# Half units of dense products placed ahead of the prompt score steps in the attention rounds of a hybrid decoder step

## The chip, the cores and the metric

The kernel runs on one core of one Trainium2 chip. The metric is the device time of one execution in microseconds (us). Everything is float32; the dense products are made of three products each (high half times high half, high times low, low times high), so each weight tile costs three matmuls per half of the columns.

## The reference

One decoder layer is computed for 512 prompt tokens and for 8 sampled sequences of 8 new tokens with a paged cache of 2048 positions each. What matters here is the attention, which is differential: two softmaxes per head are subtracted.

```python
def probs(qh, kh):
    s = jnp.einsum('bqhd,bkhd->bhqk', qh, kh).astype(jnp.float32) * scale
    return jax.nn.softmax(jnp.where(mask, s, -jnp.inf), axis=-1)

w = probs(q[..., :DH_B], k[..., :DH_B]) - lam * probs(q[..., DH_B:], k[..., DH_B:])
return jnp.einsum('bhqk,bkhe->bqhe', w.astype(v.dtype), v)
```

The prompt attends to itself in blocks of 128 queries (block g sees the first (g+1) x 128 keys). Each sampled sequence attends to its 16 pages of 128 cached positions and to its own 8 new tokens. Beside it, a gated mixer needs two more dense projections (u and va) per head, and after it come the output projection and a feed-forward block.

## The kernel before

The engines are programmed by hand. Each engine has its own list of instructions and runs it in the written order; semaphores tie the lists together. Nothing reorders them.

The stage of the change is the eight attention rounds (from about 336 us to 791 us). A round j handles prompt head j and sampled sequence j, and fills in the dense products of the projections va and u of head j. On TensorE (PE) a round is the function `batch(j)` at L1914. Its steps, with the short names used in this text:

- **k0 to k3**, `k_pages(g)` (L1925): scores of the sampled sequence against four cached key pages, 16 row entries in the trace. It waits until the pages have landed. Pages lie in eight slots; k0 and k2 share slots 0 to 3, k1 and k3 share slots 4 to 7, so the loads for k2 can be issued only when k0 has used its pages. SyncE (SP) issues them (L567).
- **p0 to p3**, `p_scores(g)` (L1948, L1949): prompt scores of query block g for both halves of the head, into PSUM banks 6 and 7. Step g waits until ScalarE (ACT) has made the exponentials of step g-1 out of the same banks (`pexp_done`).
- **H0 to H7**, `half_unit(n)` (L413 to L415): half of one weight unit of the dense products, 24 matmuls of 288 columns into banks 0 and 1. They depend on nothing of the attention, except that H0 needs banks 0 and 1 emptied of u (`u_evac`) and H4 needs them emptied of va (`va_evac`).
- **w0 to w3**, `w_turn(g)` (L1962): transposes of the prompt weights of block g. **s0 to s3**, `s_turn(g)` (L1975): transposes of the exponentials of the sampled scores. s1 waits until VectorE (DVE) has copied w1 out of its bank (`wT_copied`).
- **v0 to v3**, `v_pages(g)` (L1989): products with four value pages. v0 also waits for the exponentials of p3.

What ACT does in a round, in this order: for g = 0, 1, 2: `copy_scores(g)` (L822, after k of the same number), then `p_exp(g)` (L831 and L834, after DVE's `p_max(g)`; the second exponential also waits for `combine(g-1)` of DVE); then a weight load and `w_split_hi` (L393); then `copy_scores(3)`, `s_exp(0)`, `s_exp(1)` (L839), `p_exp(3)`, the other `s_exp`.

What DVE does in a round, in this order:

```python
p_max(0); s_max(0); p_max(1); s_max(1); combine(0)
p_max(2); s_max(2); combine(1); copy_wT(0); s_max(3)
# maximum of all sampled scores -> nmx_ready
p_max(3); combine(2); copy_wT(1); copy_sT(0)
```

(the calls of L1389 to L1411, written on fewer lines). `p_max(g)` (L1383 to L1387) adds the mask, takes the maximum and the scaled negative of it; `combine(g)` (L1354 to L1357) makes the prompt weights from the two exponentials; `s_max(g)` (L1362) needs `copy_scores(g)`; `copy_wT(g)` is L1371.

Of the kernel before, what the change touches and what calls it, by code (L numbers as in the profile page):

```python
# [160 lines left out]
def build(nc, xT, wstream, kpages, vpages, state, ptab, consts, lams, wsT, wblk, bs,  # L161
# [239 lines left out]
    def unit_mm(bank, base, c, hi, lo, k0, nk, first, last, col=0, per=0, j=0, k_sem=None):  # L401

        te.wait_ge(w_lo, base + c + 1 + (per * j if per else 0))
        slot = c % HL
        for kt in range(nk):
            if k_sem is not None:
                te.wait_ge(k_sem, k0 + kt + 1)
            whk = wh[:, slot, col + kt * P:col + (kt + 1) * P]
            wlk = wl[:, slot, col + kt * P:col + (kt + 1) * P]
            a0, z0 = first and kt == 0, last and kt == nk - 1  # L410
            for n in range(2):
                hn, ln = hi[:, k0 + kt, n * TH:(n + 1) * TH], lo[:, k0 + kt, n * TH:(n + 1) * TH]
                te.matmul(pb[:, bank + n, 0:TH], whk, hn, start=a0, stop=False)  # L413
                te.matmul(pb[:, bank + n, 0:TH], whk, ln, start=False, stop=False)  # L414
                m = te.matmul(pb[:, bank + n, 0:TH], wlk, hn, start=False, stop=z0)  # L415
        return m
# [42 lines left out]
    def wait_past(eng, sem_, n):  # L459

        if type(n) is not int or n > 0:
            eng.wait_ge(sem_, n)
# [1406 lines left out]
    def _(pe):  # L1869
# [44 lines left out]
        def batch(j):  # L1914
            def half_unit(n):

                m = unit_mm(0, U_HEADS, n // 2, xh, xl, 4 * n % KD, 4, n % 4 == 0, n % 4 == 3,
                            col=n % 2 * 4 * P, per=4, j=j)
                if n % 2:
                    m.then_inc(w_used, 1)  # L1920

            def scores(out, h, rhs):

                r = 32 * (h // 2)
                return te.matmul(out[r:r + 32], qb[:, h, :], rhs, start=(h % 2 == 0), stop=(h % 2 == 1))  # L1925

            def k_pages(g_):

                slot = 4 * (g_ % 2)
                wait_past(pe, s["st_copied"], 4 * j + max(0, g_ - 1))  # L1930
                if g_ < 2:
                    wait_past(pe, s["ao_sample"] if g_ else s["ao_prompt"], j)
                for i in range(0, 4, 2):
                    pe.wait_ge(pg_landed[(slot + i) // 2], 128 * j + 32 * (g_ // 2 + 1))
                for y in range(2):
                    for h in range(y, H, 2):
                        m = scores(pb[:, 2 + g_ % 2, :], h, pg[:, slot:slot + 4, h * P:(h + 1) * P])
                m.then_inc(pg_used, 4)

            def p_scores(g_):  # L1940

                n = (g_ + 1) * P
                if g_ == 0:
                    pe.wait_ge(hq_landed, 32 * j + 32)
                    wait_past(pe, s["b_done"], j)
                    wait_past(pe, s["osb_ready"], j)
                wait_past(pe, s["pexp_done"], 8 * j + 2 * g_)
                te.matmul(pb[:, 6, 0:n], qT[0:DH, g_ * P:n], kT[0:DH, 0:n], start=True, stop=True)  # L1948
                te.matmul(pb[:, 7, 0:n], qT[DH:P, g_ * P:n], kT[DH:P, 0:n], start=True, stop=True  # L1949
                          ).then_inc(s["pscore_ready"], 1)  # L1950

            def w_turn(g_):

                bank = 4 + (g_ % 2 if g_ < 2 else 1 - g_ % 2)
                o = g_ * (g_ + 1) // 2 * P
                pe.wait_ge(s["pw_done"], 4 * j + g_ + 1)
                if g_ < 2:
                    wait_past(pe, s["ssd_done"], j)
                else:
                    pe.wait_ge(s["sT_copied"], 5 * j + 2 + g_)  # L1960
                for kb in range(g_ + 1):
                    m = te.transpose(pb[:, bank, kb * P:(kb + 1) * P], W[:, o + kb * P:o + (kb + 1) * P],  # L1962
                                     ident[:])
                m.then_inc(s["wT_ready"], 1)

            def s_turn(g_):

                pe.wait_ge(s["sexp"], 5 * j + g_ + 1)
                if g_ < 2:
                    pe.wait_ge(s["wT_copied"], 4 * j + g_ + 1)  # L1970
                else:
                    pe.wait_ge(s["sT_copied"], 5 * j + g_ - 1)
                for i in range(4):
                    o = SEQ * g_ + i * P
                    m = te.transpose(pb[:, 4 + g_ % 2, i * P:(i + 1) * P], S[:, o:o + P], ident[:])  # L1975
                m.then_inc(s["sT_ready"], 1)
# [20 lines left out]
            wait_past(pe, s["u_evac"], j)  # L1997
            half_unit(0)
            k_pages(1)
            p_scores(1)  # L2000
            half_unit(1)
            k_pages(2)
            p_scores(2)
            w_turn(0)
            half_unit(2)
            k_pages(3)

            pe.wait_ge(s["st_copied"], 4 * j + 3)
            for y in range(2):
                for h in range(y, H, 2):  # L2010
                    m = scores(pb[:, 2, 0:DT], h, knew[:, h, :])
            m.then_inc(s["snew_ready"], 1)
            p_scores(3)
            w_turn(1)
            half_unit(3)
            s_turn(0)
            s_turn(1)
            v_pages(0)
# [61 lines left out]
            te.matmul(pb[:, 4, 0:NS], ones[:], osq[:], start=True, stop=True).then_inc(s["sss_ready"], 1)  # L2080

        batch(0)
        with pe.Fori(1, DB) as j:
            batch(j)
# [248 lines left out]
```

## Time and profile before

| | |
|---|---|
| time, median of 3 runs | 2616.36 us (2612.36 to 2616.38) |
| the profiled execution: its own time | 2614.37 us |
| the profiled execution: span from first to last instruction | 2612.4 us |
| PE busy | 2532.2 us, 97% of the span |
| the eight attention rounds | 335.6 us to 791 us |
| mean granted TensorE clock | 0.992 |

Read the busy share with care: it is an average over stages, and in the attention rounds the DMA engines are almost as full as PE. The rounds must be read from waits and from the order of single steps.

### The profile page before, as it was taken

Reading aid. Unit: us, or ns where it says so; the run is one execution under the profiler, and the core shown is the slowest. Engines: PE = TensorE matmul, PEld = TensorE weight load, DVE = VectorE, ACT = ScalarE, POOL = GpSimd, SP = SyncE. Lnnn points to the kernel's source line nnn. Section 1 sums busy time; section 2 is a strip of 40 time slices with the busy share of each in tenths; the row PEclk is TensorE's granted clock in tenths of the full one; section 3 lists DMA queues with packets and bytes.
Section 4 is the critical chain, followed back from the end, with each engine's and each line's share of the span. In section 5 each row is a group of like instructions: output and inputs, shape, how many; then the busy total and the mean of one; then the engine's idle time right before and its main releaser. Section 6 shows DMA issues by size and latency. Waiting matters only on the chain.

```text
span 2612.4 us, 49600 instructions
## 1 busy us (share of the span) xinstructions
PE 2532.2 (97%) x19608; PEld 2417.1 (93%) x19608; DVE 1463.4 (56%) x2100; ACT 1015.6 (39%) x1478; POOL 731.4 (28%) x547
## 2 busy tenths in 40 slices
PE   7999999999999999899999999999999999999997
PEld 7999977777778998799999999999999999999997
DVE  5000144455445468988888888888888302131347
ACT  5211134444435454444444444444444222222342
POOL 3433322122126500111111111111111433335774
PEclk9999999999999999999999999999999999999998
DMA  4433599999996563233333333333334442424654
GB/s 168 123 103 124 155 337 343 370 368 364 363 357 235 186 198 113 92 110 111 111 110 105 105 104 107 111 107 111 111 110 143 139 135 83 160 81 131 223 155 153
DMA packets 147369, 445.05 MB, mean 170 GB/s; under 512 B 17216, under 2 KB 39232, under 8 KB 145536
## 3 DMA queue, kind: packets, MB, share of 16 engines
q1 hardware_dynamic: 130608, 413.26, 47.0%
q10 hardware_dynamic: 15024, 24.70, 2.6%
q0 software_dynamic: 1568, 4.72, 0.4%
q8 instruction: 121, 1.98, 0.3%
q14 instruction: 48, 0.39, 0.0%
HBM read 406.05 MB, written 36.33 MB: 169 GB/s over the span
## 4 chain that ended last, share of the span: by engine, by line
PE 87%; DVE 4%; DMA 3%; issue 2%; SPq 1%; ACT 1%; POOL 1%; ACTq 0%; DVEq 0%; POOLq 0%
PE pb L2195 12%; PE pb L2197 12%; PE pb L2196 12%; PE pb L2221 7%; PE pb L2224 7%; PE pb L2223 7%; PE pb L413 5%; PE pb L415 5%; PE pb L414 5%; PE pb L2109 3%; PE pb L2111 3%; PE pb L2110 3%; PE pb L1989 2%; DMA pg<-in_kpages 2%; PE pb L1925 1%
## 5 line engine op out<-in xcount | busy, mean ns | idle before, releaser
L2195 PE MATMUL pb<-reg,uh 128*128 128x288 f32 x2408 | 712.8, 296 | 13.9 <-DVE ul L1642 5.2
L2197 PE MATMUL pb<-reg,ul 128*128 128x288 f32 x2408 | 711.6, 296 | 0.0
L2196 PE MATMUL pb<-reg,uh 128*128 128x288 f32 x2408 | 707.8, 294 | 0.0
L1041 ACT ACTIVATE uh<-ua 128x1024 fp32r<-128x1024 f32 x301 | 318.0, 1057 | 435.8 <-PE pb L2197 201.5
L2195 PEld LDWEIGHTS pb<-reg,uh 128*128 128x128 f32 x2408 | 452.4, 188 | 15.6 <-issue 9.5
L2196 PEld LDWEIGHTS pb<-reg,uh 128*128 128x128 f32 x2408 | 455.2, 189 | 0.0
L2197 PEld LDWEIGHTS pb<-reg,ul 128*128 128x128 f32 x2408 | 453.4, 188 | 0.0
L1642 DVE TENSOR_TENSOR ul<-ua,uh 128x1024 fp32r<-128x1024 f32 x301 | 367.4, 1221 | 103.7 <-ACT uh L1041 103.6
L413 PE MATMUL pb<-xh,wh 128*128 128x288 f32 x1280 | 386.7, 302 | 15.1 <-DVE xl L1286 10.1
L414 PE MATMUL pb<-xl,wh 128*128 128x288 f32 x1280 | 378.9, 296 | 0.0
L415 PE MATMUL pb<-xh,wl 128*128 128x288 f32 x1280 | 378.1, 295 | 0.0
L1265 POOL TENSOR_TENSOR ul<-ua,uh 128x1024 fp32r<-128x1024 f32 x120 | 291.9, 2440 | 288.4 <-ACT uh L1125 287.5
L398 POOL TENSOR_TENSOR wl<-wraw,wh 128x1024 fp32r<-128x1024 f32 x80 | 191.3, 2392 | 488.3 <-ACT wh L393 488.3
L2221 PE MATMUL pb<-xl,uh 128*128 128x288 f32 x1024 | 303.4, 296 | 4.0 <-POOL ul L1265 4.0
L2223 PE MATMUL pb<-xh,uh 128*128 128x288 f32 x1024 | 302.4, 295 | 0.0
L2224 PE MATMUL pb<-xl,ul 128*128 128x288 f32 x1024 | 301.9, 295 | 0.0
L1246 POOL COPY hs<-ub 128x2 f32<-128x2 f32 x88 | 52.8, 600 | 790.9 <-DVE ub L1703 631.5
L413 PEld LDWEIGHTS pb<-xh,wh 128*128 128x128 f32 x1280 | 241.8, 189 | 26.6 <-issue 23.1
L1125 ACT ACTIVATE uh<-ua 128x1024 fp32r<-128x1024 f32 x120 | 127.0, 1059 | 353.2 <-PE pb L2224 334.3
L415 PEld LDWEIGHTS pb<-xh,wl 128*128 128x128 f32 x1280 | 242.3, 189 | 0.0
L414 PEld LDWEIGHTS pb<-xl,wh 128*128 128x128 f32 x1280 | 242.0, 189 | 0.1
L393 ACT ACTIVATE wh<-wraw 128x1024 fp32r<-128x1024 f32 x80 | 84.7, 1059 | 312.9 <-PE pb L415 297.2
(254 smaller groups left out, 4363.7 us busy)
## 6 DMA issues: line engine op xcount, KB each, us to landing
ua<-in_wstream SPq DMA_DIRECT2D x292, 512.0 KB, 3.8
pg<-in_kpages SPq DMA_DIRECT2D x128, 512.0 KB, 5.8
pg<-in_vpages SPq DMA_DIRECT2D x128, 512.0 KB, 5.9
wraw<-in_wstream SPq DMA_DIRECT2D x82, 512.0 KB, 3.6
wraw<-in_wstream ACTq DMA_DIRECT2D x32, 512.0 KB, 6.4
wmore<-in_wstream SPq DMA_DIRECT2D x30, 512.0 KB, 4.0
g_d<-gv SPq DMA_DIRECT2D x44, 288.0 KB, 2.1
xh<-g_d SPq DMA_DIRECT2D x8, 1152.0 KB, 9.8
```

Source lines behind the costliest of these rows:

```text
L413: te.matmul(pb[:, bank + n, 0:TH], whk, hn, start=a0, stop=False)
L414: te.matmul(pb[:, bank + n, 0:TH], whk, ln, start=False, stop=False)
L415: m = te.matmul(pb[:, bank + n, 0:TH], wlk, hn, start=False, stop=z0)
L1041: sc.activation(uh[q % SLOTS][:], ua[src][:], ACT.Copy).then_inc(u_hi, 1)
L1265: pl.tensor_tensor(ul[dn_slot(q)][:], ua[DN_RAW[q % 4]][:], uh[dn_slot(q)][:].bitcast(F32), ALU.subtract).then_inc(u_lo, 1)
L1642: v.tensor_tensor(ul[q % SLOTS][:], ua[src][:], uh[q % SLOTS][:].bitcast(F32), ALU.subtract).then_inc(u_lo, 1)
L2195: te.matmul(out, whk, xhk, start=opens and k == 0, stop=False, skip_group_check=again)
L2196: te.matmul(out, whk, xlk, start=False, stop=False, skip_group_check=again)
L2197: m = te.matmul(out, wlk, xhk, start=False, stop=k == HK - 1, skip_group_check=again)
L2221: te.matmul(pb[:, b_ + n, 0:TH], whk, gh_[:, k, n * TH:(n + 1) * TH], start=r == r0 and kk == 0, stop=False)
L2223: te.matmul(pb[:, b_ + n, 0:TH], whk, gl_[:, k, n * TH:(n + 1) * TH], start=False, stop=False)
L2224: m = te.matmul(pb[:, b_ + n, 0:TH], wlk, gh_[:, k, n * TH:(n + 1) * TH], start=False, stop=r == r1 - 1 and kk == GRP - 1)
```

## The change

The change moves steps of the PE list within a round and nothing else. H1 comes ahead of p1 (it was behind it), H2 comes ahead of p2 (it was behind p2 and w0), H3 comes ahead of p3 (it was behind p3 and w1). Between k3 and p2 no half unit is left, and none between w1 and s0. The lists of DVE, ACT, POOL and SP are the same as before.

```diff
             wait_past(pe, s["u_evac"], j)
             half_unit(0)
             k_pages(1)
+            half_unit(1)
             p_scores(1)
-            half_unit(1)
             k_pages(2)
+            half_unit(2)
             p_scores(2)
             w_turn(0)
-            half_unit(2)
             k_pages(3)
 
             pe.wait_ge(s["st_copied"], 4 * j + 3)
@@ -2010,9 +2010,9 @@
                 for h in range(y, H, 2):
                     m = scores(pb[:, 2, 0:DT], h, knew[:, h, :])
             m.then_inc(s["snew_ready"], 1)
+            half_unit(3)
             p_scores(3)
             w_turn(1)
-            half_unit(3)
             s_turn(0)
             s_turn(1)
             v_pages(0)
```

PE's list around p2 before, from k2 (the first row) to k3 (the last). L1948 and L1949 with 384 columns are p2, L1962 is w0, the rows of L413 to L415 are H2:

```order
L1925 MATMUL pb<-pg,qb 32x512 x8
L1948 MATMUL pb<-kT,qT 128x384
L1949 MATMUL pb<-kT,qT 128x384
L1962 MATMUL pb<-ident,W 128x128
L413 MATMUL pb<-xh,wh 128x288
L414 MATMUL pb<-xl,wh 128x288
L415 MATMUL pb<-xh,wl 128x288
...
L1925 MATMUL pb<-pg,qb 32x512 x8
```

The same place after the change:

```order
L1925 MATMUL pb<-pg,qb 32x512 x8
L413 MATMUL pb<-xh,wh 128x288
L414 MATMUL pb<-xl,wh 128x288
L415 MATMUL pb<-xh,wl 128x288
...
L1948 MATMUL pb<-kT,qT 128x384
L1949 MATMUL pb<-kT,qT 128x384
L1962 MATMUL pb<-ident,W 128x128
L1925 MATMUL pb<-pg,qb 32x512 x8
```

p2 and w0 now stand behind the 24 matmuls of H2; k3 has the same work ahead of it as before.

PE's list from the new tokens' scores (first row) to v0 (last row) before. L1948 and L1949 with 512 columns are p3, L1962 is w1, then comes H3, then s0 and s1 (L1975, four transposes each):

```order
L1925 MATMUL pb<-knew,qb 32x8 x8
L1948 MATMUL pb<-kT,qT 128x512
L1949 MATMUL pb<-kT,qT 128x512
L1962 MATMUL pb<-ident,W 128x128 x2
L413 MATMUL pb<-xh,wh 128x288
L414 MATMUL pb<-xl,wh 128x288
L415 MATMUL pb<-xh,wl 128x288
...
L1975 MATMUL pb<-ident,S 128x128 x8
L1989 MATMUL pb<-pg,S 32x256 x16
```

The same place after the change:

```order
L1925 MATMUL pb<-knew,qb 32x8 x8
L413 MATMUL pb<-xh,wh 128x288
L414 MATMUL pb<-xl,wh 128x288
L415 MATMUL pb<-xh,wl 128x288
...
L1948 MATMUL pb<-kT,qT 128x512
L1949 MATMUL pb<-kT,qT 128x512
L1962 MATMUL pb<-ident,W 128x128 x2
L1975 MATMUL pb<-ident,S 128x128 x8
L1989 MATMUL pb<-pg,S 32x256 x16
```

H3 has gone from the place ahead of s0 to the place ahead of p3; s0 and s1 now follow p3 and w1 directly.

## Rows read from the trace of the kernel before

**Rows 1.** The page: span and number of instructions.
```profile
span 2612.4 us, 49600 instructions
```

**Rows 2.** PE's waits, 337 to 790 us: total us, times, longest.
```profile
PE pb L1948 <- ACT E L834: 6.1, 7, 0.9
PE pb L1975 <- DVE wT L1371: 4.9, 8, 0.6
PE pb L1925 <- DMA pg<-in_kpages: 4.7, 8, 1.4
```

**Rows 3.** Windows, 500 to 550: last three columns clock, DMA share, GB/s.
```profile
500.00:550.00 50.00, 48.45 (x441) 36.03 (x433) 26.20 (x63) 22.63 (x45) 11.58 (x9) 1.00 0.97 365
```

**Rows 4.** Timeline of PE, round 4: start, duration, step, [idle before, releaser].
```profile
506.55 1.92 PE L1925 MATMUL pb<-pg,qb 128*32 128x512 f32 x16
...
515.01 0.48 PE L1948 MATMUL pb<-kT,qT 64*128 64x256 f32 x1 [0.87 <-ACT E L834]
...
519.09 1.92 PE L1925 MATMUL pb<-pg,qb 128*32 128x512 f32 x16
...
520.94 0.59 PE L1948 MATMUL pb<-kT,qT 64*128 64x384 f32 x1
...
521.87 0.38 PE L413 MATMUL pb<-xh,wh 128*128 128x288 f32 x1
...
525.24 1.92 PE L1925 MATMUL pb<-pg,qb 128*32 128x512 f32 x16
...
527.19 0.69 PE L1948 MATMUL pb<-kT,qT 64*128 64x512 f32 x1
...
531.72 0.60 PE L1975 MATMUL pb<-ident,S 128*128 128x128 f32 x4
532.94 0.63 PE L1975 MATMUL pb<-ident,S 128*128 128x128 f32 x4 [0.62 <-DVE wT L1371]
```

**Rows 5.** Timeline of DVE, the same round.
```profile
521.91 0.43 DVE L1383 TENSOR_TENSOR pb<-pb,maskd 128x256 f32<-128x256 f32 x1 [3.14 <-PE pb L1949]
...
527.86 0.69 DVE L1362 TENSOR_REDUCE mx<-S 128x1 f32<-128x512 f32 x1 [2.26 <-ACT S L822]
...
529.11 0.42 DVE L1383 TENSOR_TENSOR pb<-pb,maskd 128x256 f32<-128x256 f32 x1
...
532.37 0.42 DVE L1371 COPY wT<-pb 128x256 f32<-128x256 f32 x1
```

**Rows 6.** Timeline of ACT, the same round.
```profile
525.43 0.58 ACT L834 ACTIVATE E<-pb,pneg 128x384 f32<-128x384 f32 x1 [1.09 <-DVE W L1357]
...
527.23 0.60 ACT L822 ACTIVATE S<-pb 128x512 f32<-128x512 f32 x1
```

**Rows 7.** Timeline of PE, rounds 1 and 2: p2 and s1 of each.
```profile
349.35 0.59 PE L1948 MATMUL pb<-kT,qT 64*128 64x384 f32 x1
...
362.07 0.63 PE L1975 MATMUL pb<-ident,S 128*128 128x128 f32 x4 [0.52 <-DVE wT L1371]
...
407.62 0.59 PE L1948 MATMUL pb<-kT,qT 64*128 64x384 f32 x1
...
419.96 0.63 PE L1975 MATMUL pb<-ident,S 128*128 128x128 f32 x4 [0.61 <-DVE wT L1371]
```

**Rows 8.** Timeline of SP, then DMA issues 512.48 to 512.84: last number us to landing.
```profile
512.78 0.34 SPq L567 DMA_DIRECT2D pg<-in_kpages  x1
...
pg<-in_kpages SPq DMA_DIRECT2D x1, 512.0 KB, 6.2
```

**Rows 9.** Timeline of PE, two later gaps; then the windows right behind them.
```profile
1072.70 0.37 PE L2195 MATMUL pb<-reg,uh 128*128 128x288 f32 x1 [3.48 <-DVE u L1692]
...
2026.19 0.37 PE L2221 MATMUL pb<-xl,uh 128*128 128x288 f32 x1 [2.66 <-POOL ul L1265]
...
1072.50:1076.00 3.50, 3.29 (x25) 3.33 (x26) 3.02 (x13) 1.47 (x4) 0.67 (x5) 1.00 0.93 296
2026.50:2030.00 3.50, 3.50 (x17) 3.50 (x16) 1.52 (x5) 1.48 (x2) 0.35 (x1) 0.51 1.01 396
```

## The prediction

> **What bounds the kernel now.** The profiled execution took 2614.37 us for a span of 2612.4 us [rows 1]; the median of the runs shown is 2616.36, 2 us higher, and I reckon from the profiled one. The page says that TensorE (PE) is busy nearly throughout, but the change touches only the attention rounds, so I read that stage by itself. First the waits of PE between 337 and 790 us [rows 2]: only three kinds. A score step waits for ACT's exponential (6.1 us in 7 times), the second transpose step s1 waits for DVE's copy of w1 (4.9 us, 8 times, 0.6 at most), and key steps wait for their pages (4.7 us, 8 times). That is 15.7 us over eight rounds of about 57 us: PE's list sets the pace. Then the windows [rows 3]: in 50 us of this stage PE is busy for 48.45, and the DMA engines for 0.97 of the time at 365 GB/s. Both are near full, so whatever PE gains may be met by a page that hasn't landed, while a loss of PE's is met by nothing. Last the timelines of round 4 on PE, DVE and ACT [rows 4 to 6], which show which chain ends at each wait.
>
> **The cost of a half unit.** H2 starts at 521.87 and k3 behind it at 525.24 [rows 4]: 3.37 us. No half unit is added or removed, no other engine's list changes. So PE's work is the same, and the price lies wholly in waits that appear or go.
>
> **H1 ahead of p1: a wait goes, another takes its place.** Before, p1 starts at 515.01 after 0.87 us of idleness, since ACT is not done with the exponentials of p0 [rows 4]. Placed behind H1, p1 comes 3.37 us of work later and finds them done. The wait of 6.1 us in all [rows 2] goes. But then k2 comes sooner, at 518.2 instead of 519.09, and it needs its fourth page. That page can't be asked for earlier, because its slot is freed by k0, which doesn't move. SP issues it at 512.78 and it lands 6.2 us later, at 518.98 [rows 8]. So k2 gains 519.09 - 518.98 = 0.1 us. The eight page waits of before are six at k2 and two at k3 (rounds 1 and 2) [rows 2]: in rounds 3 and 4 k2 waits for no page before, in the other six it does, and there it gains nothing. I take 2 x 0.1 = 0.2 us. The bound on the other side is all of the 6.1.
>
> By the Trainium skill (DMA: Bandwidth & Descriptors, Anatomy of one DMA) a transfer takes about 2.0 us plus its bytes over 436 GB/s, an estimate of 3.2 us for a page of 512 KB. By that the page would be there by 516.0, k2 would not wait, and the sum below would be some 5.9 us lower. The row above shows 6.2 us under this stage's load, and I go by the row.
>
> **H2 ahead of p2: a chain starts later.** p2 started at 520.94, right behind k2, and s1 started at 532.94, 12.00 us later [rows 4]. Between the two lies a chain over DVE and ACT with hardly a pause: p_max(2) of DVE starts at 521.91 when p2 is there [rows 5]; ACT's second exponential starts at 525.43, when DVE has made the weights of block 1; behind it comes the weight split, and only then copy_scores(3) at 527.23 [rows 6]; s_max(3) waits for that and starts at 527.86; p_max(3) starts at 529.11, combine(2) follows, and copy_wT(1) starts at 532.37 [rows 5]; s1 has waited 0.62 us for it. p3, which starts at 527.19, is not what p_max(3) waits for: p3 and w1 are both over when H3 starts, 3.37 us before s0 at 531.72, so at 528.35.
>
> Now H2 stands ahead of p2, so p2 starts at 524.31, and everything in the chain starts 3.37 us later: copy_scores(3) at 530.60, p_max(3) at 532.48, s1 at 536.31. k3 itself doesn't move, since its work ahead is the same, so in rounds 3 to 8 nothing else is late.
>
> **H3 ahead of p3: the cover is gone.** Before, PE filled that chain with 12.00 - 0.62 = 11.38 us of work, H2 and H3 among it. H2 is now ahead of the chain's start, so 11.38 - 3.37 = 8.01 us of work remain for a chain of 12.00: PE idles 3.99 us instead of 0.62, which is 3.37 more. Where H3 stands within this stretch makes no difference, if p3 behind it is early enough: it is over by 528.35 + 3.37 = 531.72, and p_max(3) comes at 532.48. So moving H3 costs nothing beside H2's move; alone it would delay p_max(3) by up to 531.72 - 529.11 = 2.6 us. It only puts the idle time next to s0 and s1, in a stretch from 531.7 to 536.3 that holds nothing but the 0.60 us of s0. Everything behind s1 (v0, the exponentials of p3, va's evacuation, H4) hangs on the same chain and shifts with it. Nothing later in the round gives it back: no other wait of PE stands there [rows 2], and the next k0 follows directly.
>
> **The sum.** Rounds 3 to 8: 6 x 3.37 = 20.2 us. In rounds 1 and 2, k3 was late for its pages before, and part of the delay is hidden by that. There the new s1 is the old p2 start plus 3.37 plus 12.00: 349.35 + 15.37 = 364.72 against 362.07, that is 2.65; and 407.62 + 15.37 = 422.99 against 419.96, that is 3.03 [rows 7]. Together 25.9, less the 0.2 of k2: 25.7 us.
>
> **The clock.** The new idle stretch is long. Two gaps from other stages show what can come of one [rows 9]: behind 2.66 us of idleness at 2026.19 the granted clock is 0.51, the level of 1.2 GHz, for about 3.5 us, with 17 matmuls in it; behind 3.48 us at 1072.70 it stays at 1.00, with 25 matmuls in the same time. So it falls at some gaps and not at others. A fall costs 3.5 x (1 - 17/25) = 1.1 us. Mine is 3.99 us idle in two parts, one ahead of s0 and one behind it; each is longer than most waits of the rounds now, of which none is over 1.4 us and none made the clock fall [rows 2, 3], and together they are longer than those gaps. Bounds: none of 8 rounds, 0; or all 8, 9 us, and twice that if falls last double. I take every second round: 4 x 1.1 = 4.4 us. In all 25.7 + 4.4 = 30.1, so 2614.4 + 30.1 = 2644.5; I say 2645.
>
> **The rivals.**
> (a) Forecast, 2645, with 0 to 9 us for the clock: 2640 to 2649, and 2 us of spread between runs on top. Chance 0.76.
> (b) The page for k2 lands sooner than in the trace and the wait at p1 is truly saved: 2644.5 - 5.9 = 2639. Against it: six of eight rounds already waited for a page. Chance 0.05. This is also the time that the rule on transfers, named above, would give.
> (c) The chain is shorter when it starts later, because ACT's split, exponential and copy find their inputs earlier or DVE has less queued: if only p3's own delay of 2.6 us counts, 8 x 2.6 = 21 us, with no fall of the clock 2635. Against it: the chain has no long pause. Chance 0.06.
> (d) The clock falls in nearly every round, and for long: 25.7 + 18 = 43.7, 2658. Chance 0.09.
> (e) Faster. The one mechanism is the wait at p1, with the price of 6.1 us saved, 2608. It needs a chain from p2 to s1 that fits under the 8.01 us of work that PE has left; it is 12.00 now, and I see 4 us nowhere in it. Chance 0.02.
> (f) The DMA engines set the pace in both kernels and PE's waits only change their names: 2614, no change. For it: a share of 0.97. Against it: page waits are 4.7 us in eight rounds, and pages are asked for only when PE frees a slot, so a later PE makes later pages. Chance 0.02.
>
> **How the numbers follow.** The time is (a)'s. The range takes (a) with its clock bounds, (b), and the upper part of (c), up to the single falls in all rounds and the spread: 2635 to 2656. Faster and slower begin at 0.2%, some 5 us, about what this kernel's measurement can tell: (e) is faster, (f) is same, all others are slower: 0.02, 0.02, 0.96.
>
> **What would show it.** In the profile after: PE's wait at p1 for ACT is gone; page waits at k2 stand in all rounds, near 0.8 to 1 us more each in those that waited before; the waits at s0 and s1 sum to about 4 us a round; p2 to s1 is still 12.0 us; a round is some 3.4 us longer than before; the granted clock falls in some rounds right behind s1. The prediction is wrong if p2 to s1 shrinks towards 8 or 9 us, if a step that I hold for covered (p3, or the exponential that it waits for) becomes the late one, or if the half clock reaches into more than the first matmuls behind each stretch.

## The result, and the profile after

The changed kernel takes 2649.8 us (median of 4 runs, 2647.4 to 2652.9) against 2616.3 us before. The ratio on record, which is not the quotient of these two medians (1.0128), is 1.0135, with a 95% interval of 1.0122 to 1.0147. The profiled execution took 2649.4 us for a span of 2647.6 us. The attention rounds, 455.5 us before (335.6 to 791.1), are 490.6 us now (336.5 to 827.1). That is 35.1 of the 35.2 us by which the span grew, so the rest of the kernel adds nothing in sum.

PE's waits in the rounds after the change (total us, times, longest), the answer to [rows 2]:

```profile
PE pb L1975 <- DVE wT L1371: 17.4, 8, 2.2
PE pb L1925 <- DMA pg<-in_kpages: 9.0, 8, 1.6
PE pb L1975 <- ACT S L839: 8.1, 8, 1.1
```

The wait for ACT at p1 (6.1 us) is gone. The waits for pages have doubled from 4.7 to 9.0, at k2 they have grown by 5.4, while the two at k3, 1.05 us, are gone; and s0 and s1 together wait 25.5 us where s1 alone waited 4.9. In all the waits went from 15.7 to 34.5 us.

Round 4 on PE after the change (start, duration, step, idle before and its releaser), to be laid beside [rows 4]:

```profile
530.80 0.48 PE L1948 MATMUL pb<-kT,qT 64*128 64x256 f32 x1
...
532.68 1.93 PE L1925 MATMUL pb<-pg,qb 128*32 128x512 f32 x16 [1.18 <-DMA pg<-in_kpages]
...
537.92 0.59 PE L1948 MATMUL pb<-kT,qT 64*128 64x384 f32 x1
...
539.03 1.92 PE L1925 MATMUL pb<-pg,qb 128*32 128x512 f32 x16
...
544.38 0.69 PE L1948 MATMUL pb<-kT,qT 64*128 64x512 f32 x1
...
546.98 0.66 PE L1975 MATMUL pb<-ident,S 128*128 128x128 f32 x4 [1.10 <-ACT S L839]
549.82 1.09 PE L1975 MATMUL pb<-ident,S 128*128 128x128 f32 x4 [2.18 <-DVE wT L1371]
550.84 3.02 PE L1989 MATMUL pb<-pg,S 128*32 128x256 f32 x32
```

From p2 to s1 it is 549.82 - 537.92 = 11.90 us, as before (12.00). p1 waits for nothing, and k2 right behind it waits 1.18 us for its page. The last row is v0, the 32 matmuls with value pages: 3.02 us, where an undisturbed one takes 1.93. The windows say why (last three columns: clock, DMA share, GB/s; rounds 1, 4 and 8):

```profile
365.60:369.00 3.40, 3.40 (x32) 1.70 (x34) 3.01 (x7) 3.37 (x9) 0.48 (x1) 0.53 0.95 301
...
549.90:553.30 3.40, 3.40 (x32) 1.83 (x36) 3.19 (x7) 2.83 (x9) 0.00 (x0) 0.53 0.81 275
...
795.70:799.10 3.40, 3.40 (x32) 1.83 (x36) 3.14 (x7) 3.38 (x10) 0.48 (x1) 0.54 0.79 264
```

The granted clock is at half, the level of 1.2 GHz, for about 3.4 us behind the idle stretch in each of the eight rounds. Before the change it stayed at full in all of them up to 791 us.

The groups of v0 to v3 and of s0 to s3 over the rounds (busy us, mean ns, idle before). Before:

```profile
L1989 PE MATMUL pb<-pg,S 128*32 128x256 f32 x1024 | 61.9, 382 | 0.4
...
L1975 PE MATMUL pb<-ident,S 128*128 128x128 f32 x128 | 18.1, 274 | 4.9 <-DVE wT L1371 4.9
```

After:

```profile
L1989 PE MATMUL pb<-pg,S 128*32 128x256 f32 x1024 | 70.6, 423 | 0.0
...
L1975 PE MATMUL pb<-ident,S 128*128 128x128 f32 x128 | 22.2, 314 | 25.5 <-DVE wT L1371 17.4 <-ACT S L839 8.1
```

So the 35.1 us are 34.5 - 15.7 = 18.8 of waits, 8.7 + 4.1 = 12.8 of the same matmuls and transposes taking longer, and 3.5 of the rest.

### The profile page after: what moved, and what is told of

Read it like the earlier page. It is cut to its first block, busy times and chain, and to the rows that moved or that the text cites. A ratio compares the mean times of both kernels' runs of the same rounds, so it can differ in the third digit from the quotient of the medians.

```text
span 2647.6 us, 49600 instructions
## 1 busy us (share of the span) xinstructions
PE 2550.2 (96%) x19608; PEld 2424.6 (92%) x19608; DVE 1461.4 (55%) x2100; ACT 1013.5 (38%) x1478; POOL 730.8 (28%) x547
## 3 DMA queue, kind: packets, MB, share of 16 engines
q8 instruction: 121, 1.98, 0.3%
## 4 chain that ended last, share of the span: by engine, by line
PE 86%; DVE 6%; DMA 3%; issue 3%; SPq 1%; ACT 1%; POOL 1%; ACTq 0%; DVEq 0%; POOLq 0%
PE pb L2195 12%; PE pb L2197 12%; PE pb L2196 11%; PE pb L2221 7%; PE pb L2224 7%; PE pb L2223 7%; PE pb L413 5%; PE pb L415 5%; PE pb L414 5%; PE pb L1989 3%; PE pb L2109 3%; PE pb L2111 3%; PE pb L2110 3%; DMA pg<-in_kpages 2%; PE pb L1925 1%
## 5 line engine op out<-in xcount | busy, mean ns | idle before, releaser
L413 PE MATMUL pb<-xh,wh 128*128 128x288 f32 x1280 | 387.7, 303 | 15.1 <-DVE xl L1286 10.2
L415 PE MATMUL pb<-xh,wl 128*128 128x288 f32 x1280 | 378.4, 296 | 0.0
L398 POOL TENSOR_TENSOR wl<-wraw,wh 128x1024 fp32r<-128x1024 f32 x80 | 191.1, 2389 | 524.3 <-ACT wh L393 524.3
L413 PEld LDWEIGHTS pb<-xh,wh 128*128 128x128 f32 x1280 | 241.8, 189 | 37.3 <-issue 33.9
L1246 POOL COPY hs<-ub 128x2 f32<-128x2 f32 x88 | 52.7, 599 | 791.1 <-DVE ub L1703 631.6
L415 PEld LDWEIGHTS pb<-xh,wl 128*128 128x128 f32 x1280 | 242.9, 190 | 0.0
```

## The experiments

Every time is a median, beside runs of the kernel before on the same chip (2613.7 to 2614.5 us in these sessions); ratios are to those runs, with their 95% interval. Where two changed kernels are compared, a difference under some 4 us lies within their intervals, and the traces must say more. "The clock fell" means that the granted clock went to half, for 3.4 us if nothing else is said.

**H1 alone moved ahead of p1.**

```diff
             k_pages(1)
+            half_unit(1)
             p_scores(1)
-            half_unit(1)
```

> The kernel before with H1 alone ahead of p1. Theory (the wait at p1 is only passed on): p1 is no longer waited for, but comes 2.4 us later in round 4, and between the starts of p1 and p2 lie at least 4.4 us of DVE and ACT (the exponentials of p1), with only k2 on PE between them. So a wait appears at p2, up to 1.0 us, or at k2 for its page, and s1 shifts with p2. Worked out per round from the start of k0 (p2 no earlier than 15.3 us behind it): about +5 us in all, 2621, no fall of the clock. Rival 1 (the wait at p1 is saved, 6.1 us): 2610. Rival 2 (pages alone decide): 2616.

Measured: 2618.8 us, ratio 1.0016 (1.0007 to 1.0025), that is 4 us slower. PE's waits in the rounds:

```profile
PE pb L1925 <- DMA pg<-in_kpages: 9.7, 8, 1.9
PE pb L1975 <- DVE wT L1371: 4.9, 8, 0.6
PE pb L1948 <- ACT E L834: 4.6, 7, 1.0
```

The wait for ACT of the third row is no longer p1's but p2's, and the page waits have doubled. A wait of 6.1 us at one step became 4.6 us at the next but one and 5.0 us more for pages between the two. Nothing was saved. I had expected no fall of the clock; it fell once in the eight rounds, behind a page wait of 1.86 us in round 5.

**H2 alone moved ahead of p2 and w0.**

```diff
             k_pages(2)
+            half_unit(2)
             p_scores(2)
             w_turn(0)
-            half_unit(2)
```

> The kernel before with H2 alone ahead of p2 and w0. Theory (the chain from p2 to s1 takes 12.0 us and starts 3.4 us later): s1 shifts by 3.4 us a round, 26 us in all, as with the whole change; the idle time stands in part at p3, which waits for the exponentials of p2 (some 2.3 us), and in part at s1 (some 1.7 us), with all of H3 between them. 2642 if the clock doesn't fall at these shorter gaps, up to 2653 if it falls in every round. Rival (p3, moved by H3, is what made the whole change slow): little over before, 2620.

Measured: 2638.5 us, ratio 1.0087 (1.0072 to 1.0103). Round 5 on PE, p3, s0 and s1:

```profile
599.32 0.69 PE L1948 MATMUL pb<-kT,qT 64*128 64x512 f32 x1 [2.07 <-ACT E L834]
...
603.85 0.60 PE L1975 MATMUL pb<-ident,S 128*128 128x128 f32 x4
606.01 0.63 PE L1975 MATMUL pb<-ident,S 128*128 128x128 f32 x4 [1.56 <-DVE wT L1371]
```

This one move gives most of the slowdown. The idle time is in two parts, 2.07 and 1.56 us, with H3 between them. The clock fell in four rounds of eight, each time behind the first part, within about 1 us of p3's start. Round 4 is one of the four; p3, then s0 and s1 in one row:

```profile
539.31 0.78 PE L1948 MATMUL pb<-kT,qT 64*128 64x512 f32 x1 [2.07 <-ACT E L834]
...
545.39 1.24 PE L1975 MATMUL pb<-ident,S 128*128 128x128 f32 x8
```

From p3 to s0 it is 6.08 us here and 4.53 in round 5, since part of H3 runs at half the clock. But s1 no longer waits, so the fall takes the place of a wait: round 4 lasts 60.07 us from p0 to p0 and round 5, without a fall, 59.75.

**H3 alone moved ahead of p3 and w1.**

```diff
             m.then_inc(s["snew_ready"], 1)
+            half_unit(3)
             p_scores(3)
             w_turn(1)
-            half_unit(3)
```

> The kernel before with H3 alone ahead of p3 and w1. Theory: DVE reaches p_max(3) at 529.1 in round 4, and p3 is now over at 531.7, so s1 shifts by 2.6 us a round, 20 us in all: 2636 without a fall of the clock, 2647 with one in every round (the idle time is in one piece, about 3 us, ahead of s1). Rival (H3 costs nothing, the chain hangs on copy_scores(3) alone): 2616.

Measured: 2644.8 us, ratio 1.0112 (1.0097 to 1.0128). PE in round 4, s1 and v0, and then DVE's p_max(3) in the same round:

```profile
548.59 1.09 PE L1975 MATMUL pb<-ident,S 128*128 128x128 f32 x4 [3.08 <-DVE wT L1371]
549.61 3.06 PE L1989 MATMUL pb<-pg,S 128*32 128x256 f32 x32
```

```profile
544.76 0.43 DVE L1383 TENSOR_TENSOR pb<-pb,maskd 128x256 f32<-128x256 f32 x1 [2.57 <-PE pb L1949]
```

DVE waits 2.57 us for p3, and s1 waits 3.08 in one piece, where it waited 0.62. From p2 to s1 it is 548.59 - 533.95 = 14.64 us, that is 2.6 more than before, as expected. The clock fell in six rounds, in the first of them for 6.8 us. So H3 alone makes the rounds slower than H2 alone does, though its wait is the shorter: 24.5 - 4.9 = 19.6 us of new waits here, and the rest of the 30 us is mostly the clock's.

**The idle stretch filled.** The changed kernel, and:

```diff
+            def fill(n):
+                for _ in range(n):
+                    te.matmul(pb[:, 3, 0:TH], wh[:, 2, 0:P], xh[:, 0, 0:TH], start=True, stop=True)
+
+            pe.wait_ge(s["st_copied"], 4 * j + 4)
+            pe.wait_ge(w_lo, U_HEADS + 3 + 4 * j)
+            fill(8)
             s_turn(0)
+            fill(14)
             s_turn(1)
```

> The changed kernel with 8 matmuls of 288 columns ahead of s0 and 14 ahead of s1, whose result in bank 3 nobody reads: they fill the idle stretch without waiting for anything new. Theory (1.4 us of each round is the half clock behind the idle stretch): the clock doesn't fall in the rounds, v0 takes 1.93 us again, and the time is 8 x 1.4 = 11 us shorter, 2639. Rival (v0 and H4 are slow for another reason, such as pages or copies that compete): 2650. If the filling overshoots the waits, a few tenths a round are added to either.

Measured: 2639.6 us, ratio 1.0091 (1.0075 to 1.0106): 10.2 us less than the changed kernel, with 176 matmuls more. Round 4 on PE (L2018 is the filling), and a window over it:

```profile
540.97 1.30 PE L2018 MATMUL pb<-xh,wh 128*128 128x288 f32 x8
542.31 0.66 PE L1975 MATMUL pb<-ident,S 128*128 128x128 f32 x4
542.73 2.09 PE L2018 MATMUL pb<-xh,wh 128*128 128x288 f32 x14
545.15 0.63 PE L1975 MATMUL pb<-ident,S 128*128 128x128 f32 x4 [0.34 <-DVE wT L1371]
545.84 1.93 PE L1989 MATMUL pb<-pg,S 128*32 128x256 f32 x32
```

```profile
545.00:550.00 5.00, 4.79 (x53) 3.69 (x54) 3.33 (x8) 4.64 (x11) 1.34 (x1) 1.00 0.85 258
```

v0 takes 1.93 us again at the full clock. What remains, some 24 us over the kernel before, is in the main the late chain. The clock fell once in the eight rounds, behind a page wait of 1.80 us.

**ACT's weight split behind copy_scores(3)**, first in the changed kernel, then in the kernel before.

```diff
-            w_load(U_HEADS, 0, 4, j, sc)
-            w_split_hi(U_HEADS, 0, 4, j)
             copy_scores(3)
+            w_load(U_HEADS, 0, 4, j, sc)
+            w_split_hi(U_HEADS, 0, 4, j)
```

> The changed kernel, and on ACT the weight split of 1.06 us (L393) moved from ahead of copy_scores(3) to behind it. Theory (ACT's list is part of the chain from p2 to s1): copy_scores(3) comes about 0.95 us sooner, p2 to s1 falls from 11.9 to about 10.95 us, the idle time at s0 and s1 from 3.3 to about 2.3 us. That is 7.6 us in all, 2642 if the clock still falls in every round; if it no longer falls behind the shorter idle time, up to 11 us more, 2631. Rival (the chain runs over p3 and DVE alone): 2650.

Measured: 2649.6 us, ratio 1.0137 (1.0122 to 1.0153): no gain. Round 4 on PE (p2, s1, v0), and p_max(3) on DVE:

```profile
537.03 0.59 PE L1948 MATMUL pb<-kT,qT 64*128 64x384 f32 x1
...
548.50 0.80 PE L1975 MATMUL pb<-ident,S 128*128 128x128 f32 x4 [2.91 <-DVE wT L1371]
549.23 3.39 PE L1989 MATMUL pb<-pg,S 128*32 128x256 f32 x32
```

```profile
544.67 0.43 DVE L1383 TENSOR_TENSOR pb<-pb,maskd 128x256 f32<-128x256 f32 x1 [0.63 <-PE pb L1949]
```

Two of my numbers were off. The chain shortened from 11.90 to 11.47 us, not to 10.95: copy_scores(3) did come earlier, but now p_max(3) waits for p3, which H3 holds back. And the 0.4 us a round that were won, 3.0 us over the eight rounds, can't be seen in the median. In the trace the waits fell by 1.7 us in all (s0 and s1 23.3 us instead of 25.5, pages 9.5 instead of 9.0), and the span is 1.7 us shorter, 2645.9 us against 2647.6; the medians can't tell so little. The clock still fell in all eight rounds, behind one idle piece of 2.9 us. More of the half clock falls on v0 (3.39 us instead of 3.02) and less on s1 (0.80 instead of 1.09).

> The kernel before with the same edit on ACT. Theory: here k3 ends only when the split does (527.1 against 527.2), so copy_scores(3) can't come sooner and s1 stays where it was; no change within 1 us, 2615. The chain would have two links of equal length, ACT's and k3's. Rival (the split is the gate in the kernel before too): the 0.6 us wait at s1 goes in all rounds, 5 us less, 2610.

Measured: 2619.5 us, ratio 1.0017 (1.0008 to 1.0026), 4 to 5 us slower, where I had expected no change. copy_scores(3) waited 1.12 us for k3, as expected, so the split was not the gate. But s1 now waits 8.2 us in all instead of 4.9. The ACT, DVE and POOL timelines of round 4:

```profile
527.66 0.60 ACT L822 ACTIVATE S<-pb 128x512 f32<-128x512 f32 x1 [1.12 <-PE pb L1925]
```

```profile
531.36 0.64 DVE L1387 TENSOR_SCALAR pneg<-pmx 128x2 f32<-128x2 f32 x1
```

```profile
529.57 2.40 POOL L398 TENSOR_TENSOR wl<-wraw,wh 128x1024 fp32r<-128x1024 f32 x1 [16.06 <-ACT wh L393]
```

The small step L1387 takes 0.17 us everywhere in the kernel before. Here it takes 0.64 and ends at 532.00, when POOL's subtraction ends at 531.97. POOL waits for ACT's split, so it moved with it, onto a step of the chain. The same row takes 0.36 to 0.66 us in all eight rounds. This explains the 3.3 us more at s1; the page waits fell by 1.6 us, and the profiled execution is one of the shorter ones (2616.0 us), so the whole of the median's 4 to 5 us is not explained.

**Half pages for k2 and k3.** The changed kernel; the four pages of k2 and the four of k3 are loaded by half, so this kernel's sampled scores are not the reference's.

```diff
-            sp.dma_start(pg[:, slot, :], src[bass.ds(phys, 1)].rearrange("a p n -> (a p) n")
+            cut = HD * H // 2 if 8 <= n < PAGES else HD * H
+            sp.dma_start(pg[:, slot, 0:cut], src[bass.ds(phys, 1)].rearrange("a p n -> (a p) n")[:, 0:cut]
```

> The changed kernel with only half of each key page loaded for k2 and k3 (eight pages of 16 a round, 256 KB instead of 512 KB each); the other half of the slot keeps older data, so the scores are not the reference's. Theory (H1 ahead of p1 gave nothing since k2 then waits for its pages): the page waits at k2, 9.0 us in all, go, and the time is 9 us shorter, 2641, give or take a few us for a clock that falls at other moments. Rival (k2 is held by something else, or the time is lost again further on): 2650.

Measured: 2646.8 us, ratio 1.0126 (1.0110 to 1.0141): 3 us less instead of 9. The two intervals overlap, so by the times alone 3 us is not told from nothing. All page waits are gone from the trace. A window over the stretch of round 4, and s0 of rounds 4 and 5 on PE (lines are one higher in this kernel):

```profile
546.50:553.30 6.80, 6.03 (x42) 3.51 (x43) 4.05 (x9) 5.99 (x12) 2.36 (x1) 0.50 0.88 304
```

```profile
544.43 0.66 PE L1976 MATMUL pb<-ident,S 128*128 128x128 f32 x4 [1.10 <-ACT S L840]
...
605.90 0.66 PE L1976 MATMUL pb<-ident,S 128*128 128x128 f32 x4 [1.10 <-ACT S L840]
```

The half clock lasts 6.8 us in five rounds of eight here, instead of 3.4, and 3.4 us in the other three. In the five, a round is 605.90 - 544.43 = 61.5 us. In the changed kernel s0 came at 546.98 and 608.37, also 61.4 us apart, with about 1.1 us of page waits in each round.

**H2 and H3 moved, H1 as before.** The edit is the change without its first two lines.

> The change without H1's part: only H2 and H3 moved. Theory (H1's move only exchanges the wait at p1 for a longer one at k2): the wait for ACT at p1 is back with about 6 us, the page waits at k2 fall from 9 to about 4, and the time is that of the whole change, 2650, within 3 us. Rival (H1 ahead of p1 is worth its 6 us): 2656.

Measured: 2652.6 us, ratio 1.0140 (1.0125 to 1.0156). The wait at p1 is back with 6.2 us, the page waits are 4.6 us. The whole change and this one can't be told apart. The clock fell in all eight rounds, in the first for 6.8 us.

**Half pages and filling together**, to see whether the clock had swallowed the gain (the sampled scores are again not the reference's).

> The changed kernel with the filling matmuls and with half pages for k2 and k3 together (the scores are not the reference's). Theory (the half clock behind the idle stretch gave back what the half pages had saved: with half pages alone it lasted 6.8 us instead of 3.4 in five rounds): with the clock kept up, the page waits are worth their full length, 10.1 us less than the filled kernel's 2639.6, so 2630. Rival (page waits at k2 are hidden or come back further on, whatever the clock does): 2637 to 2640.

Measured: 2628.8 us, ratio 1.0052 (1.0036 to 1.0069), 10.8 us less than the filled kernel. The clock did not fall in the rounds, where in the filled kernel it fell once. The only waits left in them:

```profile
PE pb L1976 <- DVE wT L1372: 2.6, 8, 0.3
```

**H2 and H3 moved, with the filling.**

> H2 and H3 moved, H1 as before, with the same filling matmuls. Theory (H1's move only exchanges the wait at p1 for one at k2): with the clock kept up, the same time as the whole change with the filling, 2639.6, within 2 us; the wait at p1 is 6 us, the page waits fall from 10 to about 4 us. Rival (H1's place is worth its wait, one way or the other): 5 us off, 2634 or 2645.

Measured: 2639.3 us, ratio 1.0096 (1.0079 to 1.0113), against 2639.6 for the whole change with the filling. The clock did not fall in the rounds. PE's waits:

```profile
PE pb L1948 <- ACT E L834: 6.2, 7, 0.9
...
PE pb L1925 <- DMA pg<-in_kpages: 3.0, 4, 1.2
```

## Why the prediction was right, and where its sizes were off

2649.8 us lies within the range of 2635 to 2656 and 4.8 above the 2645. Two terms were off, in opposite directions: the chain cost about 24 us and not 25.7, the clock at least 10.2 and not 4.4.

**H1's wait is only passed on: right.** Saved by H1 was 0.2 us in the sum. The 6.1 us at p1 went, and the waits at k2 grew by 5.4. In round 4 k2 came 12.80 us after k0 instead of 12.54, so the page landed 0.3 us later than in the trace before and the gain was none. By rounds it came otherwise than forecast: the wait at k2 grew by about 1 us in rounds 3 to 6 and 8, of which 3 and 4 had had none, and by 0.3 us at most in rounds 1, 2 and 7, which had waited before. H2 and H3 without H1 take as long as the whole change, with the filling (2639.3 and 2639.6) and without it (2652.6 and 2649.8). H1 alone costs 4 us. With half pages and the clock kept up, the waits are worth about their full length: 10.8 us for 10.1 us of waits, though one fall of the clock, some 1.4 us, went with them. The rule of the Trainium skill (DMA: Bandwidth & Descriptors, Anatomy of one DMA), by which the page would have been there in time, is fitted there to transfers that GpSimd issues. These are issued by SP, and took 6.2 us against the 3.2 of the rule with the DMA engines busy for 0.97 of the time; no run here shows a page that lands under little load.

**The chain of 12.0 us from p2 to s1: right.** It is 11.90 us after the change. With the clock kept up but for one fall the change costs 0.91% or 24 us (20 to 28 by the interval); the terms of the sum without the clock were 25.7. Idle per round at s0 and s1 is 3.28 us and not the forecast 3.99. A half unit had also covered the ends of the steps ahead of it: from p3 to the end of w1 PE is busy for 1.50 us now (544.38 to 546.98 less the wait), and for some 1.26 us before, when H3 started over w1's last transpose. From p2 to the step behind w0 it is 539.03 - 537.92 = 1.11 us now and was 521.87 - 520.94 = 0.93 before. Such ends are counted as busy and run inside the chain, so they make the wait shorter and not the time.

**"Moving H3 costs nothing beside H2's move": right for the chain, wrong for the time.** H2 alone takes 2638.5 us, H2 and H3 2652.6. With the filling in the place that H3 left, H2 and H3 take 2639.3. So H3's old place was worth 13 us. The chain is 11.9 us in both, so none of it lies there; it lies in keeping PE busy between two waits, where a fall of the clock is rarer (four rounds instead of eight) and costs some 0.3 us, because the slow matmuls fill the wait at s1.

**The clock: the term that was mis-sized.** I took four falls at 1.1 us, 4.4 us. There were eight, and filling the stretch, which left one of them, is worth 10.2 us. This makes up the 4.8 us by which the time went past 2645, less what the chain's part came out shorter. What a fall costs can be read from round 4, from s1 to the start of s2, with the same work between them. Before (s1 at 532.94 in [rows 4]):

```profile
538.80 1.04 PE L1975 MATMUL pb<-ident,S 128*128 128x128 f32 x8
```

After (s1 at 549.82):

```profile
557.09 1.03 PE L1975 MATMUL pb<-ident,S 128*128 128x128 f32 x8
```

That is 5.86 us and 7.27: a fall costs 1.4 us, and eight of them 11.3. So the bound of 9 us for eight single falls was too low, and 2649.8 lies at the edge of (a), inside it only with the 2 us of spread; no fall lasted double in this trace. The prediction also named a half clock that reaches beyond the first matmuls as a sign of being wrong. It did reach further: it lay over s1 and nearly all of v0. Why the stretch met a fall in every round and not in every second one was not tried.

**The half clock gives back what is saved elsewhere: not foreseen.** Taking 9.0 us of page waits from the changed kernel saved 3 us by the medians, since the falls grew from 3.4 to 6.8 us in five rounds; with the filling the same edit saved 10.8. In those rounds the half pages left the round at 61.4 to 61.5 us, where it was before they came (61.2 to 61.6 in rounds 3 to 7 of the changed kernel). That the clock swallows the savings is shown by the pair of half pages with and without filling; why a fall lasts twice as long there, and whether the round settles at that length for a reason, was not tried and stays open. With the weight split moved the rounds are 60.9 to 61.6 us, and that run is too close to the changed kernel to say more.

## What to carry to other kernels

A step that only feeds other engines belongs as early as its inputs allow, and independent work belongs behind it, where it covers the answer: count the work between the start of the chain and its end (8.0 us against a chain of 12.0 here), not the single wait that the profile shows. Before removing a wait, ask what the next step waits for; here the wait at p1 lasted 0.87 us, and without it k2 could start only 0.1 us sooner, because its page was due then. And keep PE's idle time in small pieces with dense work between them, since one long stretch can cost the clock as well, and then other savings may not show until the stretch is filled.

## What the runs showed of the hardware

- Behind an idle stretch of 3.3 us, with 0.66 us of transposes in it, the clock fell in eight rounds of eight (changed kernel); behind one piece of 2.9 us in eight as well (split moved); behind one piece of 3.08 us in six (H3 alone); behind 2.07 us in four (H2 alone, at p3). It fell once behind a page wait of 1.80 us (filled kernel) and once behind one of 1.86 us (H1 alone), but not behind one of 1.98 us (round 3, split moved). In the rounds before the change, with waits of 1.4 us at most, never. So the length of the wait alone does not decide.
- Twenty-two useless matmuls a round, in a place where PE waited anyway, made the kernel 10.2 us faster.
- A small DVE step can end only when an instruction of POOL does. L1387 with two columns took 0.64 us instead of 0.17 and ended with POOL's subtraction, and the kernel before has such a case off its chain: L1426, of one column, takes 1.74 to 1.82 us in each round and ends at 549.83 in round 4, as POOL's L398 does at 549.82. The Trainium skill (SBUF — State Buffer, SBUF: two separate sides) says that the two engines share a pair of ports that one of them locks for a whole instruction, VectorE only with an instruction in a mode of two ports or with two inputs in SBUF. L1426 has two inputs (rs and sgn) and agrees. L1407, with one input and one column, took 0.15 us at 529.04 under POOL's L398 (527.33 to 529.71), so not every small step is held. L1387 has one input too; what sets it apart from L1407 no run here shows.
